# First transfers on one queue, and four small moves, in a decoder block in fp32 on eight cores

## What was changed

- Two products of ones are issued where there were four.
- The four first pieces of the key weights, which ScalarE issued, are issued by SyncE, in turn with the four first pieces of x.
- The gate weights are issued ahead of the second chunk of the key weights.
- `k_convolve(0, 3)` goes from ahead of `k_take(1, 1)` to behind the scan that makes `amax`.
- `memory_values(0)` is cut in two: its first row tile stays ahead of the transposes of q (`turn_half(2, b)`), the second goes behind them.

```diff
-            for k in range(1, 4):
-                sp.dma_start(raw[0][:, k * BANK:(k + 1) * BANK], t["xt_first"][k - 1]).then_inc(x_piece[k], 16)
+            for k in range(4):
+                at_k = slice(k * BANK, (k + 1) * BANK)
+                if k == 0:
+                    sp.dma_start(head[:, 0:KT + BANK], t["xt_head"]).then_inc(x_piece[0], 16)
+                else:
+                    sp.dma_start(raw[0][:, at_k], t["xt_first"][k - 1]).then_inc(x_piece[k], 16)
+                sp.dma_start(wk_raw[:, 0, at_k], t["wk_first"][k]).then_inc(wk_loaded[k], 16)
             load(1)
+            sp.dma_start(gate_w[:, :, :].rearrange("p k g -> p (k g)"), t["gate_w"]).then_inc(gw_loaded, 16)
             sp.dma_start(wk_raw[:, 1, :], t["wk"][0]).then_inc(wk_loaded[4], 16)
-            sp.dma_start(gate_w[:, :, :].rearrange("p k g -> p (k g)"), t["gate_w"]).then_inc(gw_loaded, 16)
...
-            for k in range(4):
-                sc.dma_start(wk_raw[:, 0, k * BANK:(k + 1) * BANK], t["wk_first"][k]).then_inc(wk_loaded[k], 16)
...
             k_take(1, 0)
-            k_convolve(0, 3)
             k_take(1, 1)
...
             v.tensor_tensor_scan(amax[:, :], at_ps, ones[0:R, :], 0.0, ALU.max, ALU.mult).then_inc(g_rows, 1)
+            k_convolve(0, 3)
             q_convolve(1)
...
-            for half in (0, 1, 0, 1):
+            for half in (0, 1):
                 mm(PS[:, Z_BANK, half * BANK // 2:(half + 1) * BANK // 2], zrow[:, 0:P], zrow[:, 0:BANK // 2], start=True, stop=True)
...
-            memory_values(0)
+            memory_values(0, (0,))
             for b in range(2):
                 turn_half(2, b, probs, (xq_copied, b + 1))
+            memory_values(0, (1,))
```

More of the change, by code:

```diff
@@ L367, in load @@
                 sp.dma_start(raw[SLOT[n]][:, :], t[name][i - 1 if name == "xt" else i]).then_inc(raw_loaded[SLOT[n]], 16)
-            sp.dma_start(head[:, 0:KT + BANK], t["xt_head"]).then_inc(x_piece[0], 16)
-            for k in range(1, 4):
-                sp.dma_start(raw[0][:, k * BANK:(k + 1) * BANK], t["xt_first"][k - 1]).then_inc(x_piece[k], 16)
+            for k in range(4):
[5 more added lines that the diff above has]
+                sp.dma_start(wk_raw[:, 0, at_k], t["wk_first"][k]).then_inc(wk_loaded[k], 16)
             load(1)
+            sp.dma_start(gate_w[:, :, :].rearrange("p k g -> p (k g)"), t["gate_w"]).then_inc(gw_loaded, 16)
             sp.dma_start(wk_raw[:, 1, :], t["wk"][0]).then_inc(wk_loaded[4], 16)
-            sp.dma_start(gate_w[:, :, :].rearrange("p k g -> p (k g)"), t["gate_w"]).then_inc(gw_loaded, 16)
             sp.dma_start(XO[:, :, :], t["xo_t"]).then_inc(xo_loaded, 16)
@@ L1407, in memory_keys, with memory_values @@
                 ins.then_inc(chunk_used, 1)
-            def memory_values(i):
+            def memory_values(i, ms=range(MT)):
                 b, g = i // 2, i % 2
@@ L1415, in memory_values @@
                 h, lo = parts(n, 4)
-                for m in range(MT):
+                for m in ms:
                     x = lambda k: [a[:, 4 * g + k, m * P:(m + 1) * P] for a in (MH, ML)]
@@ L1419, in memory_values @@
                                   g == 0, g == 1)
-                ins.then_inc(chunk_used, 1)
+                if ms[-1] == MT - 1:
+                    ins.then_inc(chunk_used, 1)
             def turn_half(i, b, src, ready):
```

## The program it belongs to

```python
h = x
hn = rmsnorm(h, norm_mix)
proj = hn @ a_w_in                     # q and k | v | o | gates i, f
qk = silu(causal_dwconv(qk, a_conv_w)) # 4 taps, then q (scaled) and k, 4 heads of 128
...                                    # gates: log_sigmoid(f), cumulative sums, running maxima
s = einsum(q, k) * w_intra             # scores weighted by the gates, state carried by chunks
h = h + (head_rmsnorm(mix, a_norm) * sigmoid(o)) @ a_w_out
q = rmsnorm(h, norm_x) @ x_w_q         # 4 heads of 256
k, v = split(rmsnorm(mem, norm_mem) @ x_w_kv)
h = h + (softmax(q k^T / 16) v) @ x_w_o
n = rmsnorm(h, norm_ffn)
h = h + (silu(n @ f_w_gate) * (n @ f_w_up)) @ f_w_down
out = rmsnorm(h, norm_final)
```

## The kernel as it stood

| | before |
|---|---|
| median of 3 runs | 330.57 us (330.56 to 330.84) |
| profiled execution, its own time | 331.68 us |
| span of its slowest core | 329.9 us (the eight: 326.4 to 329.9) |
| PE busy | 317.9 us (96%) |
| DVE, ACT busy | 242.6 us (74%), 199.4 us (60%) |
| HBM over the span | 247 GB/s |

### Profiler output for the unedited kernel

The page is one execution under the profiler, slowest core; times in us unless marked ns, Lnnn a source line. Parts: engine busy times, 40 slices in busy tenths (PEclk is TensorE's granted clock), DMA queues, the critical chain, the costliest instruction groups (busy, mean ns, idle before and its releaser), DMA issues.

```text
span 329.9 us, 4310 instructions; the slowest of 8 cores (326.4 to 329.9 us)
## 1 busy us (share of the span) xinstructions
PE 317.9 (96%) x1711; PEld 263.7 (80%) x1711; DVE 242.6 (74%) x282; ACT 199.4 (60%) x247; POOL 17.7 (5%) x29
## 2 busy tenths in 40 slices
PE   6899999899999999999999999999999999999992
PEld 4668888665579979999889888888888888888982
DVE  2449588992884697878597846648988979797974
ACT  3664585129947664753548729377849495958542
POOL 3000101000002401000000000000300000000000
PEclk9999999999999999999999999999999999999998
DMA  6999993016309599999599982479999999999101
GB/s 159 332 325 324 344 326 122 0 39 220 124 13 366 145 294 383 314 321 334 184 306 292 315 307 94 160 221 303 320 346 346 351 342 349 351 342 375 54 0 64
DMA packets 13124, 81.70 MB, mean 248 GB/s; under 512 B 1840, under 2 KB 1840, under 8 KB 3888
## 3 DMA queue, kind: packets, MB, share of 16 engines
q1 hardware_dynamic: 12384, 80.12, 71.9%
q10 hardware_dynamic: 720, 1.31, 1.4%
HBM read 80.90 MB, written 0.52 MB: 247 GB/s over the span
## 4 chain that ended last, share of the span: by engine, by line
PE 60%; issue 27%; DVE 6%; DMA 3%; ACT 1%; POOL 1%; POOLq 0%; SPq 0%; DVEq 0%; ACTq 0%
PE PS L1100 12%; PE PS L1101 12%; PE PS L1102 12%; PE PS L1108 9%; DMA head<-xt_first 3%; DVE kconv L756 2%; PE PS L1298 2%; PE PS L1161 2%; PE PS L1164 2%; PE PS L1167 2%; PE PS L1343 2%; DVE rlo L698 1%; PE PS L1122 1%; PE PS L1429 1%; POOL cols L431 1%
## 5 line engine op out<-in xcount | busy, mean ns | idle before, releaser
L698 DVE TENSOR_TENSOR rlo<-raw,rhi 128x2048 fp32r<-128x2048 f32 (+1 forms) x54 | 119.7, 2238 | 16.6 <-ACT rhi L445 16.1
L445 ACT ACTIVATE rhi<-raw 128x2048 fp32r<-128x2048 f32 (+1 forms) x55 | 102.0, 1871 | 12.2 <-PE PS L1102 12.2
L1100 PE MATMUL PS<-rhi,THL 128*128 128x512 f32 (+1 forms) x144 | 55.3, 384 | 0.0
L1101 PE MATMUL PS<-rlo,THL 128*128 128x512 f32 (+1 forms) x144 | 54.7, 380 | 0.0
L1102 PE MATMUL PS<-rhi,THL 128*128 128x512 f32 (+1 forms) x144 | 54.4, 378 | 0.0
L1102 PEld LDWEIGHTS PS<-rhi,THL 128*128 128x128 f32 x144 | 27.1, 188 | 5.4
L1100 PEld LDWEIGHTS PS<-rhi,THL 128*128 128x128 f32 x144 | 27.1, 188 | 5.0
L1101 PEld LDWEIGHTS PS<-rlo,THL 128*128 128x128 f32 x144 | 27.1, 188 | 4.9
L431 POOL TENSOR_TENSOR cols<-cols 128x2 f32<-128x2 f32 (+2 forms) x8 | 9.4, 1178 | 254.9 <-DVE cols L723 166.8
L756 DVE SCALAR_TENSOR_TENSOR kconv<-kpre,rear,kconv 128x512 f32<-128x512 f32 x24 | 17.8, 750 | 6.1 <-ACT kconv L491 5.5
L1100 PE MATMUL PS<-MH,rhi 128*128 128x256 f32 x64 | 18.2, 285 | 0.0
(11 more groups left out here) (231 smaller groups left out, 627.5 us busy)
## 6 DMA issues: line engine op xcount, KB each, us to landing
raw<-up SPq DMA_DIRECT2D x11, 1024.0 KB, 18.8
raw<-down SPq DMA_DIRECT2D x10, 1024.0 KB, 19.8
raw<-gate SPq DMA_DIRECT2D x9, 1024.0 KB, 18.0
raw<-xn SPq DMA_DIRECT2D x4, 1024.0 KB, 13.3
raw<-mk SPq DMA_DIRECT2D x4, 1024.0 KB, 14.3
raw<-xq SPq DMA_DIRECT2D x4, 1024.0 KB, 7.0
raw<-xo SPq DMA_DIRECT2D x4, 1024.0 KB, 7.3
raw<-xt SPq DMA_DIRECT2D x3, 1024.0 KB, 21.8
```

The source lines that it names most:

```text
L445: sc.activation(rhi[HSLOT[m]][:, 0:split_to(m)], raw[SLOT[m]][:, 0:split_to(m)], ACT.Copy).then_inc(hi_ready, 1)
L698: v.tensor_tensor(rlo[SLOT[m]][:, 0:split_to(m)], raw[SLOT[m]][:, 0:split_to(m)], rhi[HSLOT[m]][:, 0:split_to(m)].bitcast(F32), ALU.subtra ...
L1100: mm(dst, wh, xh, start=first and k == 0, stop=False)
L1101: mm(dst, wh, xl, start=False, stop=False)
```

## A guess before measuring

TensorE, busy 317.9 of 329.9 us, was taken as the bound; closing its idle stretches at the start (1.0 us), gates (1.2 us) and transposes of q (0.6 us) sums to 2.8 us, giving 327.8 us, range 326.4 to 329.7 us.

## Timing with the edit

Change in run time: -0.84%.

The median went from 330.57 us (330.56 to 330.84) to 328.41 us (328.2 to 328.7), 2.2 us or 0.65% less; the ratio of the runs on record is 0.9916, with a 95% interval of 0.9897 to 0.9936. The three timings of the kernel before lie low: in 63 later runs its median is 331.7 us, and against such runs the changed kernel measured 0.9907, 3.1 us less.

What follows compares the result with a forecast made beforehand.

Steps and rivals of the forecast that it cites:

- The start: Before the second piece's products at 12.95 us: most of TensorE's 1.52 us idle gap goes as pieces land in use order; 1.0 us.
- the sum is of TensorE's idle stretches: Whole kernel: TensorE is the bound, so the gain adds its idle stretches at start, gates and transposes of q; 2.8 us.
- The ones: Before first data: the ones end at 5.15 us, 1.70 us before data comes; two fewer free nothing by themselves.
- the slow products: First real products at the start: they stay slow, 2.04 us for four against 1.15 us later.
- The gates: Gates: the scan comes before TensorE asks, ending its 1.31 us wait, as VectorE's 2.32 us convolution moves; 1.2 us.
- the later gate rows should follow: Gates: VectorE's idle time behind the scan takes up the moved convolution, so later rows gain too; within the 1.2 us.
- The turns of q: Transposes of q: half a memory product fills TensorE's stop while ScalarE copies for 0.61 us; 0.6 us.
- Passed on to the end: Feed-forward stage: bound by products whose chunks arrive early, so it should pass the gain on to the end.
- The rival of the forecast: Start: slow level holds for second piece, 2.6 us more; ScalarE's exponentials eat gates' gain; 331.8 us; slower by over 0.2%: 0.06.

## Looking back

### Why the prediction was right in the time, and which of its steps were wrong

The forecast was 327.8 us, 2.8 us less than before; the time is 328.41 us, 2.2 us less, and 3.1 us less (a ratio of 0.9907) when both kernels were run again. Direction and rough size came out, but two of the three terms were reached by a wrong step. That their sum came near is in part luck: the start gave its gain by another way than the one forecast, and a price of the gates' wait that the forecast did not see made up for a wait that took the old one's place.

**The main cause.** The time is that of the slowest of eight cores. Before the change that was a core whose first data came late: the first product stands at 4.8 to 7.6 us on the eight cores, and the two slowest spans (329.8 and 329.9 us) are of cores that began at 7.6 and 6.9 us. A second delay comes out when the first is gone: after TensorE's stop for the scan by which VectorE makes the running maxima of the gates, the granted clock falls to 0.50 on some cores, and twelve products and a transpose take 4.45 us instead of 3.1. In the profile of the kernel before, no core fell there. Of the 16 profiled cores of kernels that keep this wait and issue the first pieces from two queues, as before, 1 fell behind it; of 16 in the two kernels that issue them from one, 4 did, and in both profiles the slowest core is one of these. So with the three edits of the start alone (two products of ones, one queue, gate weights earlier) the kernel took 0.9987 of the time before, only 0.4 us less. With both delays gone the slowest core stands 0.7 us above the median core instead of 2.0 us, and the median core itself is 1.8 us faster, by the scan's wait and the turns of q. Shown by undoing one part of the changed kernel at a time: it is at 0.9907 of the time before; with the start put back as it was, at 0.9964, and with the convolution put back ahead of the scan, at 0.9974. On the kernel before, the convolution's move alone gave 0.9962, and the cut of the memory product around the transposes of q alone 0.9985: with the start's 0.9987 that is 0.66% by adding, and 0.93% measured.

**The start: 1.0 us forecast, from the wrong quantity.** The forecast read a gap of 1.52 us of TensorE ahead of the second piece's products on the profiled core and let most of it go. That core was the slowest, and one of the late ones; on the earliest core the first half of the keys was over at 31.1 us before and after, and with the start edits alone the median core stays at 328.0 us. The step that failed is "the sum is of TensorE's idle stretches": it took the stretches of one core for those of the kernel. What the edits give is the spread, 31.1 to 34.7 us before and 31.1 to 32.4 us after at that point. ScalarE took the first piece of x at 4.0 to 6.8 us on the eight cores with two queues, and at 3.4 to 4.1 us with one; what the first product waits for, the first piece of the key weights, reached VectorE at 4.2 to 7.0 us and at 4.2 to 5.3 us. The Trainium skill, page "DMA: Bandwidth & Descriptors", section "Queues, rings and completion order", says that the queues of SyncE and ScalarE are rings on the same 16 DMA engines, and that an engine goes round between the queues it has work for, a packet at a time. The trace agrees in this much: from two queues the first pieces of x and of the key weights landed 0.2 to 0.3 us apart on the eight cores, from one queue that of x 0.7 to 1.6 us ahead. The queue and the earlier gate weights were not tried apart.

**The ones: right that they free nothing, wrong on the slow products.** The forecast said that two fewer products of ones ahead of the first data free nothing, and that the first real products stay slow. With four products of ones put back into the changed kernel the ratio is 0.9907, the same. But the first products were not slow everywhere before: four took 1.20 us on a core where data came at 4.8 us, right behind the ones, and 2.07 us where it came at 7.6 us. With two they take 2.04 us on all eight cores. The run with four shows that this costs nothing in the end.

**The gates: 1.2 us forecast, 0.8 us on the plain path, and a price that was not seen.** The wait of 1.31 us for the scan went, as forecast, when a convolution moved from ahead of it to behind it. The step that failed is that "the later gate rows should follow": the convolution now stands ahead of the maxima over the chunks, and TensorE waits 0.53 us there. From the second sum of squares to the spreading of the maxima one core of before takes 21.6 us and one of after 20.8 us, 0.8 us less. In the timed runs the move alone made the median core 1.2 us faster; where the other 0.4 us come from is not shown. The forecast did not see that the same wait can let the clock fall. With the wait partly filled by two products of ones, and the convolution left where it was, TensorE still stopped for 0.45 to 0.85 us, and the clock stayed at 1.00 on all eight cores; the time of that kernel, 0.998 (0.9952 to 1.0008), does not settle what this is worth. The Trainium skill, page "TensorE: Matmul & The Clock Gate", Part 1, puts it so: "the default state is throttled, and activity releases the throttle." The trace agrees with the two levels: on the slowest core with the start edits alone 1.00 ahead of the stop, 0.50 from 64.6 to 68.0 us, and 1.00 again behind it.

**The turns of q: 0.6 us forecast, 0.6 us measured.** From the row transposes ahead of the product for q (before, at 168.9 us) to the first ones ahead of the feed-forward stage, an undisturbed core took 53.9 us (168.9 to 222.8 us) before and 53.3 us (168.1 to 221.4 us) after; the cut of the memory product alone gave 0.9985.

**Passed on to the end: right.** From the last row transposes of the feed-forward stage to the last product the two cores take 91.7 us (228.8 to 320.5) and 91.8 us (227.4 to 319.2).

**The rival of the forecast**, that pieces from one queue land later and the slow level lasts for a second piece, did not come: the second piece's products begin at 9.5 us on the slowest core instead of 12.95 us, and four of them take 1.17 us.

### What to carry to other kernels

Where the time is that of the slowest of several cores, look at the spans of all of them first, and lay the earliest and the latest core side by side at a few points: a gap on the slowest core may be its own, and closing it gives the spread and nothing more. When two delays each can set the slowest core, each tried alone can look small, and the second may show only when the first is gone; undo one at a time in the kernel that has both. A wait of TensorE (1.7 us here) may cost nearly its length again in clock (1.4 us), on some cores, so it is worth moving work out from ahead of it or filling it.

### What the runs showed of the hardware that was not expected

With four pieces from each of two queues, the first of them reached ScalarE at 4.0 to 6.8 us, from core to core; with the same eight pieces in turn on one queue, at 3.4 to 4.1 us, though the eight issues then stand one behind the other (the last at 4.07 us). Over all profiles it is 4.0 to 7.1 us on 32 cores and 3.3 to 5.2 us on 56. From two queues one core of each neighbouring pair (0 and 1, 2 and 3, and so on) is the late one: the first piece of the key weights reached VectorE at 4.2 to 5.0 us on the one and at 5.7 to 7.3 us on the other, in 16 pairs of 16. Why the pair splits is not shown.

The fall of the clock behind the scan's wait is not sure. In the four profiled executions that kept the wait whole (the kernel before; the start edits alone; the memory product's cut alone; the start edits with that cut) 22 of the 32 cores waited 1.3 to 1.5 us, and none of them fell to 0.50; 10 waited 1.7 us, and 5 of these fell. Of the 10, 8 are in the two kernels that issue from one queue.

At the very start products ran at the slow spacing while the profile's column for the clock reads 1.00. On core 2 of the kernel with the start edits alone, four products took 2.04 us from 4.9 us on, in this stretch:

```profile
3.00:6.00 3.00, 1.57 (x5) 0.96 (x4) 1.64 (x3) 1.24 (x2) 0.61 (x3) 1.00 0.84 203
```

The first record of the clock that the trace has of this core is at 9.98 us, so the column says nothing of this stretch; there the duration of an instruction tells more.
